# A diffusion trunk step: the merge follows the branches in one block, score blocks of one width, other waits at the end

**Profile.** How to read it: one execution, slowest core, us unless ns; L and a number is a source line. 1 busy time by engine, 2 the same in 40 slices (tenths; PEclk the granted TensorE clock), 3 DMA queues, 4 the chain that set the end, 5 groups by cost and what they waited for, 6 DMA issues and landing times. The chain is left out here.

```text
span 2428.1 us, 45451 instructions
## 1 busy us (share of the span) xinstructions
PE 2302.6 (95%) x17744; PEld 2043.4 (84%) x17744; DVE 1411.5 (58%) x2760; ACT 1139.2 (47%) x1851; POOL 476.6 (20%) x599
## 2 busy tenths in 40 slices
PE   4999999999999999999969998958999999999996
PEld 3899999999999999999969997846777777777774
DVE  4563555635456363545632434477787788778766
ACT  5545445444454545445430202215665665566564
POOL 0111112102021211112101112422223223223212
PEclk8999999999999999999989999978999999999998
DMA  7012121120212112121175643354888878788877
GB/s 266 29 48 76 32 76 41 55 68 28 86 38 65 48 46 75 32 80 38 58 251 166 221 143 130 113 201 182 299 299 295 300 289 302 295 295 303 311 288 262
DMA packets 230649, 378.32 MB, mean 156 GB/s; under 512 B 12248, under 2 KB 162088, under 8 KB 230479
## 3 DMA queue, kind: packets, MB, share of 16 engines
q1 hardware_dynamic: 215668, 330.76, 38.0%
q0 software_dynamic: 14640, 44.97, 6.7%
q10 hardware_dynamic: 170, 0.05, 0.0%
HBM read 331.27 MB, written 44.60 MB: 155 GB/s over the span
## 5 line engine op out<-in xcount | busy, mean ns | idle before, releaser
L731 PE MATMUL bank<-HT,W 128*128 128x384 f32 x5760 | 1050.4, 339 | 11.2 <-ACT HT L310 6.8
L731 PEld LDWEIGHTS bank<-HT,W 128*128 128x128 f32 x5760 | 997.2, 189 | 15.2 <-issue 7.3
L2435 DVE TENSOR_TENSOR WL<-WF,WH 128x2048 fp32r<-128x2048 f32 x192 | 433.9, 2286 | 152.3 <-ACT WH L2336 152.3
L2336 ACT ACTIVATE WH<-WF 128x2048 fp32r<-128x2048 f32 x192 | 358.5, 1917 | 200.0 <-DMA WF<-in_w_e_down_dram 124.8
L1465 PE MATMUL bank<-YO,W 128*128 128x384 f32 x960 | 176.0, 339 | 16.5 <-ACT YO L1483 16.5
L2195 POOL DMA_INDIRECT x_d<-YS,IDX x15 | 86.3, 5754 | 504.1 <-DVE YS L2473 504.1
L1465 PEld LDWEIGHTS bank<-YO,W 128*128 128x128 f32 x960 | 168.4, 190 | 18.6 <-issue 16.8
L2281 PE MATMUL bank<-WH,XH 128*128 128x512 f32 x512 | 167.7, 409 | 0.0
L2281 PE MATMUL bank<-WH,XL 128*128 128x512 f32 x512 | 160.0, 394 | 0.0
L2287 PE MATMUL bank<-WL,XH 128*128 128x512 f32 x512 | 137.2, 390 | 0.0
L1306 POOL TENSOR_TENSOR KH<-X 128x256 f32<-128x256 f32 x32 | 26.5, 837 | 552.1 <-DVE X L1074 381.6
(11 more groups left out here) (296 smaller groups left out, 3399.3 us busy)
## 6 DMA issues: line engine op xcount, KB each, us to landing
WF<-in_w_e_gate_dram SPq DMA_DIRECT2D x64, 1024.0 KB, 8.1
WF<-in_w_e_up_dram SPq DMA_DIRECT2D x64, 1024.0 KB, 8.0
WF<-in_w_e_down_dram SPq DMA_DIRECT2D x64, 1024.0 KB, 9.5
W_FULL<-in_w_in_dram SPq DMA_DIRECT2D x80, 512.0 KB, 3.7
AM<-in_w_ada_dram SPq DMA_DIRECT2D x16, 1024.0 KB, 5.7
sg_d<-QR SPq DMA_DIRECT2D x48, 192.0 KB, 1.9
GL<-sg_d POOLq DMA_DIRECT2D x48, 192.0 KB, 3.4
AW<-in_w_ada_dram SPq DMA_DIRECT2D x4, 2048.0 KB, 17.2
```

Source lines behind the costliest of these rows:

```text
L731: ins = nc.tensor.matmul(bank[:, 0:CH], W[:, slot, a, k, :], HT[:, b, k, at * CH:(at + 1) * CH], start=(i == 0 and k == 0), stop=(i == 2 a ...
L2336: nc.scalar.activation(WH[:, q % NR_], WF[:, q % 8], ACT.Copy).then_inc(h_made, 1)
L2435: nc.vector.tensor_tensor(WL[:, q % NR_], WF[:, q % 8], WH[:, q % NR_].bitcast(F32), ALU.subtract).then_inc(l_made, 1)
```

**Starting point.**

- time, median of 3 (lowest to highest): 2428.26 us (2425.45 to 2428.77)
- the profiled execution: time, span: 2429.75 us, 2428.1 us
- TensorE matmul busy: 2302.6 us (95%)
- VectorE, ScalarE, GpSimd busy: 1411.5, 1139.2, 476.6 us
- branch products, L731, 128x384: 5760 records, 1050.4 us
- merge products, L1465, 128x384: 960 records on YO, 176.0 us
- low part of a weight, L2435, VectorE, 2048 elements: 2286 ns
- high part of a weight, L2336, ScalarE, 2048 elements: 1917 ns
- weight load of a score block, L781: 106 ns shortest

**Reference program.**

```python
# T = 1152 tokens (1024 latent, 128 context), D = 1024, 8 heads of 128, 16 experts
h = rmsnorm(x, norm1) * (1.0 + sc1) + sh1
x_in, bg, cg, q, zf, zb, iv, og, ga, gb = split_proj(jnp.dot(h, w_in))
ya = jnp.dot(bg * short_conv(cg * x_in, conv_w, conv_b, row_w), w_out_a)     # branch A
ob, S = hgrn2_branch(q, zf, zb, iv, og, lb, onorm, s0)                       # branch B: per head,
yb = jnp.dot(ob, w_out_b)                                                    # decayed scores x values
mix = jnp.dot(sigmoid(ga) * ya + sigmoid(gb) * yb, w_o)
x = x + g1 * mix
h2 = rmsnorm(x, norm2) * (1.0 + sc2) + sh2
x = x + g2 * expert_choice_ffn(h2, w_router, w_e_gate, w_e_up, w_e_down)     # 16 experts
y = rmsnorm(x, final_norm)
```

**Change tried.** Three parts. The merge's code moves into the branch block, behind the last head on each engine, so that no barrier stands between them. In the last head, at tile 6, chunk 0 of `ya_d` is loaded into `Y0`, storage of branch tiles that are then no longer used (their order in memory is changed for this); GpSimd makes its high part, VectorE its low part, and the first four merge steps take them. The first twelve steps go chunk by chunk, the modulation rows and the loads of their weights get another schedule, and `ob_d` is loaded later. The two 64x64 score blocks of a tile become four of 32x64. In the expert block the last expert's context products move from slot 3 of up to slot 1, and the last residual loads wait for these and for the last low part of up, not for its last product.

```diff
+        def order(p, s):
+            if (p, s) == (0, 0):
+                return [(m, n) for n in range(NCH) for m in range(4)]
+            return [(m, n) for m in range(4) for n in range(NCH)]
+        MOD_STEPS = [4, 7, 10, 12, 14, 16] + [3 * b for b in range(6, NB)]   # was: every third, from step 0
+        def y0_load(sp):
+            sp.wait_ge(ya_out[0], NH * 32)
+            sp.wait_ge(ya_out[1], NH * 16)
+            sp.wait_ge(scanned, NH * 6)
+            sp.dma_start(Y0[:], ya_d.rearrange("(k p) t -> p k t", p=P)[:, :, 0:CH]).then_inc(y0_in, 16)
+        def merge_sync(sp):
+                sp.wait_ge(product, NH * NS)
+                for n in range(1, NCH):
+                    ... load chunk n of ya_d into YO_FULL[:, 1]; behind n == 1 mod_weights(sp, 0)
+                ... biases; mod_weights 1, 2; w_out_a tiles 4 to 7 behind m_product b + 5
+                        if b == 8:
+                            sp.wait_ge(am_mm, 4)
+                            mod_weights(sp, 4)
+                            sp.wait_ge(y0_kept, 2)
+                            sp.wait_ge(m_product, 4)
+                            ... load the three chunks of ob_d
+        def merge_gpsimd(pool):
+                pool.wait_ge(y0_in, 16)
+                nc.gpsimd.tensor_copy(Y0H[:], Y0[:]).then_inc(y0_hi, 1)
+        # TensorE, before the first four steps
+                            if early:
+                                pe.wait_ge(y0_hi, 1)
+                            if step < 2:
+                                pe.wait_ge(gate_read, NH * 6 + 5 + step)
+                            else:
+                                pe.wait_ge(sg_used, step + 1)
+                                    if early and m == 0 and b == 1 and k % 4 == 0:
+                                        pe.wait_ge(y0_lo, k // 4 + 1)
+                                    rhs = (Y0H, Y0L)[b][:, k, :] if early else src[:, k, n * CH:(n + 1) * CH]
+        # VectorE
+                dve.sem_inc(sg_used, 4)
+                dve.wait_ge(y0_hi, 1)
+                for half in range(2):
+                    ks = slice(4 * half, 4 * half + 4)
+                    nc.vector.tensor_tensor(Y0L[:, ks], Y0[:, ks], Y0H[:, ks].bitcast(F32),
+                                            ALU.subtract).then_inc(y0_lo, 1)
+                nc.vector.memset(BI[:], 0.0)
+                nc.vector.memset(NI[:], 0.0).then_inc(bi_zero, 1)
+                low(0, 3)
+                dve.wait_ge(head_stored, NH + 1)
+                for j, (m, n) in enumerate(order(0, 0)):
+                    gate(0, 0, m, n)
+                    ... modulation rows; chunk 1 behind gate 1, chunk 2 behind gate 4; low parts of w_out_a
+                    if j == 2:
+                        dve.wait_ge(y0_lo, 2)
+                        nc.vector.tensor_copy(YO[:, 1, :, 0:CH], Y0L[:].bitcast(F32)).then_inc(y0_kept, 1)
@@ sync engine, last head
                     for t, js in enumerate(fills()):
+                        if last and t == 6:
+                            y0_load(sp)
@@ scores
-                                                of[:, level_k, base + ks:base + ks + size],
+                        return nc.tensor.matmul(out[ks:ks + 32, qs:qs + size],
+                                                of[:, level_k, base + ks:base + ks + 32],
...
-                    block_of(both, fwd, HALF, HALF, 0, 64, 64)
-                    block_of(both, bwd, HALF, HALF, 64, 0, 64)
+                    for j in range(2):
+                        block_of(both, fwd, HALF, HALF, 32 * j, 64, 64)
+                        block_of(both, bwd, HALF, HALF, 64 + 32 * j, 0, 64)
@@ between branch and merge
-        next_stage()
@@ expert block, last residual loads
                 sp.wait_ge(y_out, 32 * LAST)
-                done(sp, "u", LAST)
+                sp.wait_ge(ctx_used, at("u", LAST, 3) + 1)
+                sp.wait_ge(l_made, at("u", LAST, 3) + 1)
@@ expert block, TensorE
-                    if kp % 4 == 3:
-                        if kind == "u" and kp == 3 and e:
+                    ctx_at = 1 if (kind, e) == ("u", LAST) else 3
+                    if kp == ctx_at:
+                        if kind == "u" and e:
                             pe.wait_ge(ys_made, 3 * e - 2)
-                        for c in range(kp - 3, kp + 1):
+                        if ctx_at < 3:
+                            pe.wait_ge(h_made, q - kp + 4)
+                        for c in range(4):
```

More of the change, by code:

```diff
@@ L454, in trunk @@
         XW = P + 1
+        CU = br("CU", [P, 2, CH])
+        CC = br("CC", [P, 2, CH])
+        CY = br("CY", [P, 2, CH])
+        KH = br("KH", [P, 2, 2, 2, P])
+        KHT = br("KHT", [P, 2, 4, P])
+        ZS = br("ZS", [P, 2, CH])
+        VT = br("VT", [P, 2, CH])
+        RM = br("RM", [P, 3 * XW])
+        after_y0 = br.at
         QT = br("QT", [P, T])
@@ L472, in trunk @@
         OB = br("OB", [P, 2, P])
-        CU = br("CU", [P, 2, CH])
-        CC = br("CC", [P, 2, CH])
-        CY = br("CY", [P, 2, CH])
         CWP = br("CWP", [P, NCOL])
@@ L638, in level_diffs @@
             ins.then_inc(made, 1)
+        MIX = nc.alloc_sbuf_tensor_at("MIX", [P, KT, T], F32, offset=hi - KT * T * 4)
+        YO = nc.alloc_sbuf_tensor_at("YO", [P, 2, KT, T], F32R, offset=HT_OFF)
+        mg = Region(nc, after_h, hi - KT * T * 4)
+        YO_FULL = nc.alloc_sbuf_tensor_at("YO_FULL", [P, 2, KT, T], F32, offset=HT_OFF)
+        OBL_FULL = nc.alloc_sbuf_tensor_at("OBL_FULL", [P, KT, T], F32, offset=mg.at)
+        OBL = mg("OBL", [P, KT, T], F32R)
+        Y0 = nc.alloc_sbuf_tensor_at("Y0", [P, KT, CH], F32, offset=after_h)
@@ new lines, in trunk, with mod_weights @@
+        Y0L = nc.alloc_sbuf_tensor_at("Y0L", [P, KT, CH], F32R, offset=after_h)
+        Y0H = nc.alloc_sbuf_tensor_at("Y0H", [P, KT, CH], F32R, offset=after_h + KT * CH * 4)
+        assert after_y0 >= after_h + 2 * KT * CH * 4
+        GL = mg("GL", [P, 4, CH])
+        MP = mg("MP", [P, 2, CH])
+        BI = mg("BI", [P, 16, 64])
+        NI = mg("NI", [P, 4, 64])
+        AM = nc.alloc_sbuf_tensor_at("AM", [P, KT, GW], F32, offset=W_OFF + 4 * SLOT)
+        NB = 2 * KT
+        def mod_weights(eng, b):
+            eng.dma_start(AM[:], w_ada_v[:, :, 2 * D + b * GW:2 * D + (b + 1) * GW]).then_inc(am_in, 16)
@@ new lines, in trunk @@
+        ch_in = [sem(f"ch_in{i}") for i in range(2 * NCH)]
+        ch_hi = sem("ch_hi")
+        ch_lo = sem("ch_lo")
+        sg_in = [sem(f"sg_in{i}") for i in range(4)]
+        sg_used = sem("sg_used")
+        m_product = sem("m_product")
+        m_part = sem("m_part")
+        m_a = sem("m_a")
+        m_sum = sem("m_sum")
+        am_in = sem("am_in")
+        am_mm = sem("am_mm")
+        am_row = sem("am_row")
+        am_fix = sem("am_fix")
+        bi_in = sem("bi_in")
+        bi_zero = sem("bi_zero")
@@ new lines, in trunk @@
+        mod_out = sem("mod_out")
+        g2_out = sem("g2_out")
+        y0_in = sem("y0_in")
+        y0_hi = sem("y0_hi")
+        y0_lo = sem("y0_lo")
+        y0_kept = sem("y0_kept")
+        MOD_STEPS = [4, 7, 10, 12, 14, 16] + [3 * b for b in range(6, NB)]
[8 more added lines that the diff above has]
+            sp.dma_start(Y0[:], ya_d.rearrange("(k p) t -> p k t", p=P)[:, :, 0:CH]).then_inc(y0_in, 16)
@@ new lines, in merge_sync @@
+        def merge_sync(sp):
+                sp.wait_ge(product, NH * NS)
+                for n in range(1, NCH):
+                    cols = slice(n * CH, (n + 1) * CH)
+                    sp.dma_start(YO_FULL[:, 1, :, cols],
+                                 ya_d.rearrange("(k p) t -> p k t", p=P)[:, :, cols]).then_inc(ch_in[n], 16)
+                    if n == 1:
+                        mod_weights(sp, 0)
+                sp.wait_ge(bi_zero, 1)
+                for j in range(4):
+                    sp.dma_start(BI[32 * j:32 * j + 2],
+                                 b_ada[0, 2 * D:6 * D].rearrange("(b j i) -> j b i", j=4, i=64)[j]
+                                 .partition_broadcast(2)).then_inc(bi_in, 16)
+                    sp.dma_start(NI[32 * j:32 * j + 2],
+                                 norm2[0].rearrange("(b j i) -> j b i", j=4, i=64)[j]
+                                 .partition_broadcast(2)).then_inc(bi_in, 16)
+                for b in range(1, 3):
+                    sp.wait_ge(am_mm, b)
+                    mod_weights(sp, b)
+                for b in range(4, NB):
+                    if b < 8:
+                        sp.wait_ge(m_product, b + 5)
+                        if b == 6:
+                            sp.wait_ge(am_mm, 3)
+                            mod_weights(sp, 3)
+                    else:
[4 more added lines that the diff above has]
+                            sp.wait_ge(m_product, 4)
+                            for n in range(NCH):
+                                cols = slice(n * CH, (n + 1) * CH)
+                                sp.dma_start(OBL_FULL[:, :, cols],
```

(281 more changed lines are left out.)

6 lines of the change are left out of this document (removed).

**Forecast.** TensorE was taken to set the time in both touched stages, with nothing to do at the branch-merge seam. Summed: 2428.3 - 19 (seam) + 3 (score blocks) + 0 (tail) = 2412 us, range 2403 to 2422.

**Outcome.** New time over old: 0.9900, so faster.

| | before | after |
|---|---|---|
| time, median of four | 2427.23 us (2425.45 to 2428.77) | 2403.63 us (2402.11 to 2404.24) |
| ratio | | 0.9900 (0.9888 to 0.9912) |
| span of the profiled execution | 2428.1 us | 2401.7 us |
| TensorE matmul records | 17744 | 18032 |
| TensorE matmul busy | 2302.6 us (95%) | 2290.4 us (95%) |

The kernel is 1.0% faster, 23.6 us by the medians: inside the range that was given, at its lower edge, and half as much again as the 16 us forecast.

A forecast was written before the change was run, and what follows sets the result against it.

The forecast's parts named there:

- The score blocks: Scores in 72 branch tiles: 32 matmul records for 28, at 22 ns each; 6 us without overlap, 3 us slower taken.
- The strongest way to the other side: Score matmuls: every added record costs a full weight load of 0.106 us, 30 us, giving 2440 us; chance of slower 0.03.
- The seam: Between branch and merge: nearly all idle time goes, 21.8 us on the path, less costs; net 19 us saved.
- The 16.5 us of idle time: TensorE from 1230 to 1250 us, between branch and merge: 16.5 us idle, nearly all to be removed.
- The slow restart: TensorE's clock before and behind the restart at the merge: 0.50 to 0.82 of full speed, 2 us lost.
- The late low half of chunk 0: Merge start: made behind the last head's final vector work, an estimated 1.7 us a half, about 1 us late.
- two small gaps: TensorE idle early in the merge, 1.4 us in 1250 to 1260 and 1.9 us in 1270 to 1280; 3.3 us saved.
- the moved loads: Modulation weight loads moved, with more semaphores cleared at the next seam: an estimated cost of 2 us.
- The tail: Kernel's end: last residual loads wait for the landed scatter, not the last up product; new waits and moved products worth 0.

**Why the prediction was right in direction and missed the size.**

**Main cause.** The change took 1.0% (2427.23 to 2403.63 us, ratio 0.9900, 0.9888 to 0.9912) by two things. The larger is that TensorE no longer stands idle for 16.5 us between branch and merge; this is worth 14.3 us (10 to 18), for the change without its new score blocks (seam, moved loads and tail) has the ratio 0.9941 (0.9924 to 0.9957). The smaller is the width of the score blocks, two of 64x64 in a tile that became four of 32x64: changed alone in the kernel before they give 0.9969 (0.9958 to 0.9980), 5 to 10 us, and in the profile the branch ends 11.9 us earlier.

**The score blocks: wrong, by their sign.** The prediction took the 28 records of a tile (two for each small matmul) as evenly spaced in 0.63 us, 22 ns each, and charged four more records: 3 us in all, at most 6. The step that failed is that mean. Cut into windows of 0.04 us, the 0.63 us are 0.26 us for four records of the two 64-wide blocks and the rest for twenty-four records of 32-wide ones, up to 23 of them in flight at once. All 32 records of the new form take 0.47 us, so the term is -0.16 us a tile, -11 us over 72 tiles in the profile (-8 to -10 us by the timed runs), and not +3. The row itself had the hint: its form was 128*64, and the line's groups named two forms. The same operation in two forms must not be given one mean.

Why the 64-wide blocks are slow was looked at in two runs. With the second of them moved to the end of the tile, work and records unchanged, a tile's scores take 0.88 us and the kernel is 19 us slower (1.0078, 1.0061 to 1.0094): going into the 64-wide form and out of it costs time, about 0.25 us a visit, for one block or two. With all blocks 64 wide there is no change of width within a tile, and yet it takes 1.19 us, 42 ns a record against 15 ns (1.0183, 1.0163 to 1.0204): fewer run at once. The Trainium skill, TensorEngine Tiling (Array Packing), Tiling Modes, says that tiles of one mode run independently, that at 128 rows there are two tiles of 64 columns or four of 32, and that changing the mode, not just the tile, drains TensorE. Both runs agree with it; the 0.25 us and the 42 against 15 ns are measured here. How the 0.16 us divide between the drain and the smaller overlap is not shown.

**The strongest way to the other side: refuted.** It was that each added record pays a full weight load of 0.106 us, 30 us in all, 2440 us. Weight loads of 32-wide blocks overlap: up to 17 are in flight in a window of 0.04 us, and all 32 records take 0.47 us.

**The seam: right in kind, too large by 5 us.** It was put at 19 us, and 14.3 were measured. The 16.5 us of idle time went as forecast, and the clock stayed at 1.00 there. The slow restart, put at 2 us, was 2.2: the first 24 merge products took 6.90 us before, and after 5.09 us with a wait of 0.39 us among them.

```profile
1248.12 6.90 PE L1465 MATMUL bank<-YO,W 128*128 128x384 f32 x24 [16.48 <-ACT YO L1483]
```

The late low half of chunk 0 cost 0.4 us for an expected 1. Chunk 1 came 0.3 us late. Two terms were mis-sized: two small gaps soon behind the restart, 3.3 us, which were counted as gone, and the moved loads, put at 2 us together with the semaphores. The gaps were waits for modulation weights, and such waits did not go: they were 3.9 us in all before and are 5.9 us after. The greater part is one wait of 5.2 us, to 1303.2, and behind it the clock is low; windows of the kernel after:

```profile
1299.00:1303.20 4.20, 0.00 (x0) 0.00 (x0) 0.00 (x0) 0.00 (x0) 0.00 (x0) 0.97 0.95 318
1303.20:1305.10 1.90, 1.84 (x65) 1.62 (x65) 0.00 (x0) 0.37 (x1) 0.00 (x0) 0.50 0.07 22
1305.10:1308.50 3.40, 3.40 (x20) 3.40 (x17) 2.29 (x4) 0.69 (x1) 0.26 (x1) 0.81 0.66 192
1308.50:1312.00 3.50, 3.50 (x22) 3.50 (x21) 0.56 (x1) 0.00 (x0) 1.35 (x3) 1.00 0.85 277
```

With TensorE idle for 5.2 us the granted clock is 0.50 right after (1.2 GHz) and 1.00 again from 1308.5 on. The modulation rows and the 48 products behind the wait took 10.9 us, and the same work in a round ahead of it 9.5, so the clock cost another 1.4 us. The DMA engines are 95% busy in the gap: the three loads of `ob_d`, 4.7 MB, are issued from 1280.5 on, and the modulation weights issued behind them at 1289.6 land 13.6 us later. In the kernel before, these three loads were issued from 1246.1 to 1253.3, and TensorE had restarted at 1248.1, so they too ran mostly beside the merge and not under the idle seam:

```profile
L1397 SPq DMA_DIRECT2D OBL_FULL<-ob_d x3: 3034/3530/3821, 1246.1 to 1253.3; - x3
DMA to landing us min/median/max: 14.4/15.0/15.7
```

What they had to do with the two small gaps there was not tested. That the burst, and not a shortage of bandwidth, is the cause of the 5.2 us after was shown by moving it. Behind the weights that had waited, it stopped the next ones for 4.8 us, and the kernel took 2403.42 us (0.9899). In three pieces between the weights it left a wait of 0.6 us, and the kernel took 2396.87 us (0.9873, 0.9857 to 0.9890). So some 6.6 us of what the seam could give were given back some 80 us later, where the prediction had 2 us of cost.

**The tail: right, as far as the traces show.** New waits ahead of the last residual loads were put at nothing, because the last residual loads wait for the last scatter and not for the up products. From scatter to first load it is 5.05 us, before 5.17 us. The tail was not run alone; the 0.8 us that the profiles differ in behind the merge are within what two executions differ by.

**The sum.** -19 + 3 = -16 us was forecast; -14 us for the seam and -8 to -10 us for the score blocks is what the runs give, and the whole change measured -23.6. The two errors, 5 us too much and 11 to 13 us too little, had opposite signs and partly hid each other: that the time still fell into the range, at its edge, owes something to luck.

**What to carry to other kernels.**

Before small matmuls get a price, split their time by form: ask for records in flight in windows of a few hundredths of a microsecond, and try all the blocks between two large products in one narrow width (here 32), even where this means more instructions. When a seam is closed or loads are moved, look at which loads with a date stand behind a large transfer: here it had to go one piece at a time between them, not as a burst. A gain that is forecast at a seam is only worth what the following hundred microseconds don't give back.

**What was not expected of the hardware.**

- More instructions took less time: 32 records of 32-wide blocks in 0.47 us, 28 records with four 64-wide ones among them in 0.63 us, all 28 of them 64-wide in 1.19 us.
- Two 64-wide blocks next to each other take 0.26 us, one by itself 0.24 us. The place of a block in the order was worth 0.25 us a tile, 19 us a kernel.
- Splitting up a burst of 4.7 MB of loads moved the kernel by 6.6 us, and moving it in one piece by nothing. Over the whole merge (1219.4 to 1449 us) the DMA engines are 60% busy in the kernel after; from 1280 to 1299 us they are 97% busy with the loads in a row and 68% with them spread.
